# The residual gate as half products, and p's product mixed with the last down group

## The edit

The gate of p is formed as four more frames of seven half products, of kind H, each for two output tiles. The last down group and the product of p become one stage of 48 units in a mixed order (Z). In it ScalarE, VectorE and GpSimd form the operands of the gate, piece by piece: ScalarE scales rows, squares them, rounds high parts and moves p's results out; VectorE adds pairs of down units, forms sums and low parts. The four quarters of two gate tiles stay in PSUM while they are scaled, put through the sigmoid, multiplied by p's product and added to the residual. The final norm is taken in two halves of the frames, and the output is stored in 16 half rows over two queues. The core of the diff, with cuts:

```diff
-ROLES = "XVXWXVX"
-OPERANDS = (0, 1, 2, 5, 4, 6, 3)
-HALVES = (2, 0, 1, 3)
+ROLES = {"U": "XVXWXVX", "H": "XVXVXWX"}
+OPERANDS = {"U": (0, 1, 2, 5, 4, 6, 3), "H": (0, 1, 2, 6, 4, 5, 3)}
+COPY_OF = {"U": {2: 1, 4: 3, 5: 2}, "H": {2: 1, 3: 2, 4: 3}}
+PIECE_HALF = {"U": (1, None, None, 2, 0, 1, 3), "H": (1, None, None, 1, 0, 2, 3)}
...
 UNITS = CH * KT
+Z_PIECES = (("D", 0), ("D", 1), ("E", 0), ("D", 2), ("E", 1), ("D", 3), ("E", 2), ("E", 3))
 FRAMES = [("U", 0), ("U", 1)]
 for _g in range(1, GROUPS - 1):
     FRAMES += [("U", 2 * _g), ("D", _g - 1), ("U", 2 * _g + 1)]
-FRAMES += [("U", FT - 2), ("U", FT - 1), ("D", GROUPS - 2), ("D", GROUPS - 1)]
+FRAMES += [("U", FT - 2), ("U", FT - 1), ("D", GROUPS - 2), ("Z", GROUPS - 1)]
+FRAMES += [("H", FT + _r) for _r in range(KT // 2)]
+MIXED = []
+for _kind in "DDDDDDEDEEDDEDEEDDEEEEEE":
+    _first = sum(_k == _kind for _k, _u in MIXED)
+    MIXED += [(_kind, _first), (_kind, _first + 1)]
 
...
+            def mixed():
+
+                fr = LAST
+                pe.wait_ge(mid_split, FT)
+                pe.wait_ge(p_split, 2)
+                for s, (kind, u) in enumerate(MIXED):
+                    q = fr.piece + Z_PIECES.index((kind, u // 6))
+                    if u % 6 == 0:
+                        pe.wait_ge(piece_split, q + 1)
+                    if s < 8:
+                        pe.wait_ge(ffn_read, fr.read + s - 7)
+                    elif MIXED[s - 8][0] == "D":
+                        pe.wait_ge(ffn_read, fr.read + MIXED[s - 8][1] // 2 + 1)
+                    else:
+                        pe.wait_ge(ple_read, MIXED[s - 8][1] // 2 + 1)
+                    m, c = u // CH, u % CH
+                    out = bank(fr.unit_bank(s), CW)
+                    for b in range(2):
+                        col = slice((2 * (m % 2) + b) * P, (2 * (m % 2) + b + 1) * P)
+                        if kind == "D":
+                            x_h, x_l = (x[mid_slot(2 * fr.n + b)][:, c * CW:(c + 1) * CW] for x in (mid_hi, mid_lo))
+                        else:
+                            x_h, x_l = (x[:, b, c * CW:(c + 1) * CW] for x in (p_hi, p_lo))
+                        pe.matmul(out, piece_hi(q)[:, col], x_h, start=b == 0, stop=False)
+                        pe.matmul(out, piece_hi(q)[:, col], x_l, start=False, stop=False)
+                        mm = pe.matmul(out, piece_lo(q)[:, col], x_h, start=False, stop=b == 1)
+                    mm.then_inc(ffn_done, 1)
+
+            up(0, 0, lows(FFN_LOW, 0, "B11"))
...
+            norm(2, 2, bank(0, CW))
+            up(0, 6, lows(FFN_LOW, 0, "T4"))
             pe.wait_ge(root_done, 2 * CH)
             for fr in FRAME[1:]:
-                if fr.kind == "U":
+                if fr.kind == "D":
+                    down(fr.n)
+                elif fr.kind == "Z":
+                    mixed()
+                elif fr.n == FT:
+                    n = len(FFN_LOW)
+                    up(FT, 0, lows(GATE_LOW, n, "B11"))
+                    up(FT, 1, lows(GATE_LOW, n, "T1"))
+                    up(FT, 2, lows(GATE_LOW, n, "T2"))
+                    pe.wait_ge(ple_read, UNITS // 2)
+                    norm(3, 0, bank(0, CW))
+                    norm(3, 1, bank(1, CW))
+                    up(FT, 3, lows(GATE_LOW, n, "B22"))
+                    pe.wait_ge(root_done, 2 * CH + 1)
+                    norm(3, 2, bank(0, CW))
+                    up(FT, 4, lows(GATE_LOW, n, "T3"))
+                    up(FT, 5, lows(GATE_LOW, n, "B21"))
+                    up(FT, 6, lows(GATE_LOW, n, "T4"))
+                    pe.wait_ge(root_done, 3 * CH)
+                else:
                     for i in range(PRODUCTS):
...
+            def last_norm(name, out, terms):
+
+                half = 0 if name == "L" else HT
+                for c in range(2):
+                    for n, x in enumerate(terms):
+                        mm = pe.matmul(out[:, c * 512:c * 512 + HW], ones[:], x[:, half + c * HW:half + (c + 1) * HW],
+                                       start=n == 0, stop=n == len(terms) - 1)
+                mm.then_inc(norm_done, 1)
+
+            pe.wait_ge(h_acc, sums_upto(KT // 2 - 1, "aR"))
+            pe.wait_ge(h_sq, 2 * KT - 2)
+            last_norm("R", ps[:, 6 * 512:8 * 512], (acc, ple[:, KT - 1, :]))
+            pe.wait_ge(h_sq, 2 * KT)
+            last_norm("L", ps[:, 2 * 512:4 * 512], (acc, ple[:, KT - 2, :], ple[:, KT - 1, :]))
...
+                if fr.before is LAST and fr.opens(i):
+                    banks = [LAST.unit_bank(s) // 2 for s in range(len(MIXED) - 8, len(MIXED))]
+                    s = len(MIXED) - 8 + banks.index(fr.region(i))
+                    if MIXED[s][0] == "E":
+                        pe.wait_ge(ple_read, MIXED[s][1] // 2 + 1)
+                    else:
+                        pe.wait_ge(ffn_read, fr.before.read + MIXED[s][1] // 2 + 1)
+                if fr.kind == "H" and f > FT and i == 0:
+                    pe.wait_ge(h_added, 4 * (f - FT) - 2)
+                if fr.kind == "H" and f > FT and i in (1, 5):
+                    pe.wait_ge(h_acc, sums_upto(f - FT - 1, "aR" if i == 1 else "aL"))
+                if fr.kind == "H" and f > FT and i == 5:
+                    pe.wait_ge(h_added, 4 * (f - FT) - 1)
+                if i in COPY_OF[fr.kind]:
+                    pe.wait_ge(ffn_copied, 3 * f + COPY_OF[fr.kind][i])
+                opens, x = fr.opens(i), OPERANDS[fr.kind][i]
...
+            def ple_out(k):
+
+                s = MIXED.index(("E", 2 * k))
+                b = LAST.unit_bank(s)
+                row = ple[:].rearrange("p k t -> p (k t)")[:, k * 2 * CW:(k + 1) * 2 * CW]
+                act.wait_ge(ffn_done, LAST.event + s + 2)
+                if k >= 9:
+                    act.wait_ge(op_sum, summed2 + max(GATE_SUMS[t + str(i)] for t in ("T1", "T2", "T3") for i in range(2)))
+                act.activation(row.rearrange("p (c n) -> p c n", c=2),
+                               ps[:, b * 512:(b + 2) * 512].rearrange("p (c n) -> p c n", c=2)[:, :, 0:CW], ACT.Copy
+                               ).then_inc(ple_read, 1)
+
+            def scale_row(i):
+
+                act.wait_ge(ffn_read, tile_read(i))
+                act.activation(scaled_row(i), x_res[:, i, :], ACT.Copy, scale=g_col(2, i)).then_inc(y_made, 1)
...
+            high("B11", 1)
+            high("T1", 0)
+            scale_row(1)
+            high("B11", 0)
+            pieces_upto(LAST.piece + 6)
+            square_row(2)
...
+            high("T4", 1)
+            ple_out(4)
+            pieces_upto(gate0 + 1)
+            high("T1", 3)
+            ple_out(5)
+            high("B21", 0)
...
+            def copy_h(r, name, i):
+
+                fr = UP[FT + r]
+                act.wait_ge(ffn_done, fr.event + i + 1)
+                if r > 0:
+                    act.wait_ge(ffn_read, fr.before.read + ORDER.index(name) + 1)
+                elif name == "bR":
+                    act.wait_ge(pool_stored, 32)
+                else:
+                    act.wait_ge(acc_done, 3 * (KT - 1) - 1)
+                act.activation(halves(stage_h[name]), product_out(fr, i), ACT.Copy).then_inc(ffn_copied, 1)
...
+            def sigmoid_h(r, name):
+
+                place = quarter(r, name)[2]
+                if name == "bL":
+                    act.wait_ge(ffn_read, UP[FT + r].read + 4)
+                else:
+                    act.wait_ge(h_scaled, 3 * r + ORDER.index(name) + 1)
+                act.activation(place, place, ACT.Sigmoid).then_inc(h_open, 1)
...
+            def square_h(r, name):
+
+                k, half, place = quarter(r, name)
+                act.wait_ge(h_added, 4 * r + ORDER.index(name) + 1)
+                x = halves(x_res[:, k, half])
+                if k == 0:
+                    act.wait_ge(norm_done, 3 * CH)
+                    act.activation(halves(acc[:, half]), x, ACT.Square).then_inc(h_sq, 1)
+                elif name == "bR" or r == KT // 2 - 1:
+                    act.activation(halves(ple[:, k, half]), x, ACT.Square).then_inc(h_sq, 1)
+                else:
+                    act.activation(place, x, ACT.Square).then_inc(h_sq, 1)
...
+            def gate_sum(name, i):
+
+                k, m, y = GATE_OPERAND[name], HK + i, scaled_row(i)
+                if name in ("T1", "T3"):
+                    dve.wait_ge(y_made, HK + y_order.index(i) + 1)
+                if name in ("T3", "T4"):
+                    dve.wait_ge(ffn_read, tile_read(m))
+                if name == "T1":
+                    op_add(k, i, op_sum_at(k, i), y[:, HT:T], None, y[:, 0:HT], ALU.subtract)
+                elif name == "T3":
+                    op_add(k, i, op_sum_at(k, i), x_res[:, m, HT:T], m, y[:, HT:T], ALU.subtract, 2)
+                elif name == "T2":
+                    dve.wait_ge(op_sum, summed2 + GATE_SUMS[f"T3{i}"])
...
+            def gate_low(name, i):
+
+                k, n = GATE_OPERAND[name], high2 + GATE_HIGH[name + str(i)]
```

(235 more changed lines are left out.)

429 lines of the change are left out of this document (244 added, 185 removed).

## What the kernel has to compute

```python
def trunk_layer(...):
    ...
    x = x + merged @ w_out
    ffn_out, new_conv = conv_ffn(rmsnorm(x, g_ffn), conv_buf, w_up, w_dw, b_dw, w_down)
    x = x + ffn_out
    x = x + (p_i @ w_ple) * jax.nn.sigmoid(rmsnorm(x, g_ple) @ w_ple_gate)
    return x, new_pool, new_k, new_v, new_conv
...
y = rmsnorm(x, g_final)
```

## Baseline

| what | value |
| --- | --- |
| device time, median of 3 | 1570.12 us (1569.95 to 1570.44) |
| profiled execution: its own time, span | 1567.62 us, 1565.8 us |
| PE busy in the span | 1514.5 us (97%) |
| DVE, ACT, POOL busy | 848.2 (54%), 495.6 (32%), 674.3 us (43%) |
| chain that ended last | PE 92%, DVE 4%, issue 2%, DMA 1% |
| granted TensorE clock, mean | 0.991 |

### Profiler output for the unedited kernel

The page is one execution under the profiler, slowest core; times in us unless marked ns, Lnnn a source line. Parts: engine busy times, 40 slices in busy tenths (PEclk is TensorE's granted clock), DMA queues, the critical chain, the costliest instruction groups (busy, mean ns, idle before and its releaser), DMA issues.

```text
span 1565.8 us, 25546 instructions
## 1 busy us (share of the span) xinstructions
PE 1514.5 (97%) x10616; PEld 1471.5 (94%) x10616; DVE 848.2 (54%) x1301; ACT 495.6 (32%) x875; POOL 674.3 (43%) x436
## 2 busy tenths in 40 slices
PE   7999999999999999999999999999999999999992
PEld 7988888889999999998999999999999999998992
DVE  7564444443232136667745647456464574686665
ACT  6025444443100021244332423324233243432211
POOL 2431213223333434346574655646656466623330
PEclk9999999999999999999999999999999999999996
DMA  6310211100111114111111201211012111311102
GB/s 247 131 43 16 71 66 62 35 28 29 40 54 41 42 53 152 41 32 50 55 52 44 69 28 54 61 42 61 28 55 68 41 55 31 103 45 41 41 14 111
DMA packets 37402, 91.33 MB, mean 58 GB/s; under 512 B 5528, under 2 KB 5536, under 8 KB 37160
## 3 DMA queue, kind: packets, MB, share of 16 engines
q1 hardware_dynamic: 34552, 80.95, 15.8%
q10 hardware_dynamic: 2736, 8.76, 1.4%
HBM read 83.00 MB, written 9.83 MB: 59 GB/s over the span
## 4 chain that ended last, share of the span: by engine, by line
PE 92%; DVE 4%; issue 2%; DMA 1%; ACT 0%; POOL 0%; SPq 0%; DVEq 0%; ACTq 0%; POOLq 0%
PE ps L974 28%; PE ps L722 28%; PE ps L998 5%; PE ps L1000 5%; PE ps L999 5%; PE ps L734 5%; PE ps L736 5%; PE ps L735 5%; PE ps L857 2%; PE ps L879 2%; PE ps L831 2%; DVE h_lo L1392 1%; DVE x_res L1952 1%; DVE op_lo L1721 0%; DMA w_raw<-w_stream 0%
## 5 line engine op out<-in xcount | busy, mean ns | idle before, releaser
L642 POOL TENSOR_TENSOR w_hi<-w_raw,zero 128x1024 fp32r<-128x1024 f32 x56 | 106.0, 1892 | 539.7 <-PE ps L722 252.2
L676 POOL TENSOR_TENSOR w_lo<-w_raw,w_hi 128x512 fp32r<-128x512 f32 x154 | 220.9, 1441 | 211.0 <-ACT w_hi L1220 211.0
L974 PE MATMUL ps<-op_hi,w_hi 128*128 128x264 f32 x1232 | 252.3, 286 | 4.9 <-DVE op_lo L1721 2.2
L974 PE MATMUL ps<-op_lo,w_hi 128*128 128x264 f32 x1232 | 252.0, 286 | 0.0
L974 PE MATMUL ps<-op_hi,w_lo 128*128 128x264 f32 x1232 | 251.6, 286 | 0.0
L974 PEld LDWEIGHTS ps<-op_hi,w_hi 128*128 128x128 f32 x1232 | 192.6, 189 | 6.3 <-issue 3.6
L974 PEld LDWEIGHTS ps<-op_lo,w_hi 128*128 128x128 f32 x1232 | 191.8, 189 | 0.0
L974 PEld LDWEIGHTS ps<-op_hi,w_lo 128*128 128x128 f32 x1232 | 191.5, 189 | 0.0
L998 PE MATMUL ps<-mid_hi,w_hi 128*128 128x352 f32 x528 | 170.2, 322 | 0.0
L1000 PE MATMUL ps<-mid_hi,w_lo 128*128 128x352 f32 x528 | 170.0, 322 | 0.0
L999 PE MATMUL ps<-mid_lo,w_hi 128*128 128x352 f32 x528 | 170.0, 322 | 0.0
(11 more groups left out here) (206 smaller groups left out, 2758.5 us busy)
## 6 DMA issues: line engine op xcount, KB each, us to landing
w_raw<-w_stream SPq DMA_DIRECT2D x132, 256.0 KB, 2.8
w_raw<-w_stream SPq DMA_DIRECT2D x58, 512.0 KB, 3.7
x_in<-xT SPq DMA_DIRECT2D x8, 528.0 KB, 7.6
x_res<-xT ACTq DMA_DIRECT2D x8, 528.0 KB, 6.7
o_y<-x_res ACTq DMA_DIRECT2D x8, 528.0 KB, 2.9
bias_lines<-bias_line SPq DMA_DIRECT2D x1, 3072.0 KB
bias_sb<-bias_lines SPq DMA_DIRECT2D x4, 640.0 KB, 6.2
o_v<-vT SPq DMA_DIRECT2D x4, 272.0 KB, 2.1
```

Source lines behind the costliest of these rows:

```text
L642: pool.tensor_tensor(w_hi[k][:], w_raw[k][:], zero[:].broadcast_to([P, KT * P]), ALU.add).then_inc(w_hi_done, 1)
L676: pool.tensor_tensor(piece_lo(q), x, piece_hi(q).bitcast(F32), ALU.subtract).then_inc(piece_split, 1)
L974: mm = pe.matmul(region(fr, i, c), w[:, col], part[OPERANDS[i]][:, b, c * HW:(c + 1) * HW], start=opens and b == 0 and n == 0, stop=b == H ...
```

## On the chip

Run time went down by 1.0%.

The kernel after takes 1553.65 us (median of four runs, 1552.56 to 1555.69) where the kernel before, timed beside it, takes 1570.03 us (1569.62 to 1570.44): 16.4 us less, a ratio of 0.9897, with a 95% interval of 0.9884 to 0.9909. The time was forecast at 1550.5 us, in a range of 1544 to 1559.

A forecast was written before the change was run, and what follows sets the result against it. TensorE was taken to bound the last stages until the last gate product, then a VectorE, ScalarE and store chain. Gains of about 10 us (gate), 1 to 2 (mixing) and 8 (tail) summed to 19.5, giving 1550.5 us, range 1544 to 1559.

The forecast's parts named there:

- Gate products: From the end of p's products to the last gate product: 98.3 us before, 88.5 after, a gain of about 10 us.
- four frames cost 81.5 us of TensorE: Gate stage: a frame of seven half products takes about 20.4 us, as in the up projection, so four take 81.5.
- The later three frames bound by TensorE: Gate frames two to four: other engines need an estimated 10 to 15 us a frame each, less than TensorE's frame.
- 2 us of norm and 5 us of waits in the first frame: First gate frame: 2 us norm matmuls, 5 us waits as T3's last low parts queue on VectorE behind two thirds of a reciprocal.
- the 88.5 forecast: Predicted time of the whole gate stage, set against 98.3 us before: four frames plus the first frame's norm and waits.
- Mixing p with the last down group: Stage ahead of the gate: same matmul count, small pauses at old borders go, VectorE gets operand sums; net gain 1 to 2 us.
- Tail of 24.5 us: After the last gate product: quarter steps, two half reciprocals, sixteen half scalings take about 24.5 us, down from 32.5; gain 8 us.
- The steps of short quarters ahead of the norm: Start of the tail: a quarter's steps of about 0.7 us replace a full gate row and square; no separate gain given.
- The other side: Before the gate: slowed VectorE and ScalarE leave some 44 sums and low parts open, about 30 us, giving 1580 us; slower 0.05.

## Review

### Why the forecast came close, and which steps of it missed

The main cause of the 16.4 us is that a pair of gate tiles takes seven half products where eight plain ones would stand. With one product added back to each of the four frames the kernel took 1565.24 us in place of 1553.65, 11.6 us more, and TensorE's gate stage grew by the whole time of four products. The second is the final norm in halves: with that alone put back to whole rows the kernel took 1560.18 us, 6.5 us more. These two add up to 18.1 us. Some of it is taken back in the gate stage, which gained 8.8 us and not 11.6, as its first two frames took 25.7 and 22.5 us where the last two took 20.7, 6.8 us more, against 4.8 us that the gate before lost around its norm (98.3 us for eight tiles that take 93.5 at the pace of its last seven); a smoother border ahead of the gate adds 2.6. Against these stand 1.7 us ahead of the changed stages, where the matmuls of the down projection start 161.8 ns apart and no longer 160.4: the kernel before, with nothing but its weight buffers and those behind them moved by 1600 bytes, as the change moves them, shows the same spacing.

- **Gate products, a gain of about 10 us.** The trace shows 8.8 us, from 98.3 to 89.5 us. The step that four frames cost 81.5 us of TensorE was nearly right, as the last two frames, 20.7 us each, show.
- **The later three frames bound by TensorE.** That missed for the second, which took 22.5 us; TensorE waited near its end, 1.2 us of it for the residual sum of a quarter. VectorE had itself stood idle for 1.5 us there, for a square that ScalarE made only behind the rounding of a weight piece, and ScalarE had waited 3.2 us for that piece from GpSimd. No run changes that order, so this is read from the trace alone. The third and fourth frame took 20.7 us.
- **2 us of norm and 5 us of waits in the first frame, behind the low parts of T3, the operand of the fifth half product.** The frame took 25.7 us, 5.2 over 20.5, so the sum of 7 was too high, and the place was wrong as far as the trace goes: the wait that shows is 1.92 us for a weight piece that ScalarE rounds only behind the first root. Yet VectorE's queue was the limit next to it. With that piece rounded early the frame became longer, 27.7 us, with 1.76 us of wait for T3's low parts; with the reciprocals cut to 32 columns as well it took 23.6 us. That the four frames came within 1 us of the 88.5 forecast is luck in part: 1.8 us too much in the first stood against some 2 too little in the second.
- **Mixing p with the last down group, 1 to 2 us.** It gave 2.6 us to the end of p's products, and the 1 us above the forecast happens to make up for the 1 us that the gate products fell short by. The forming of operands in steps is worth much more than that: with the gate held back until 24 of its 28 low parts were made, the kernel took 1567.5 us, 13.9 us more, of which the wait is 10.7 and a first frame partly at the lower clock 2.5. The forecast had taken that for granted and put no price on it.
- **Tail of 24.5 us, a gain of 8 us.** This term was mis-sized: the tail took 26.5 us and gained 6.0. The steps of short quarters ahead of the norm were to save time and saved almost none: with the final norm alone back to whole rows the tail took 32.2 us, where it had taken 32.5 before the change. When TensorE ended at 1524.2 us, VectorE still had the quarter ahead to multiply and add, and read the last one only at 1526.1; and a table load of 1.28 us and a root of 0.71 stood before the first reciprocal, which began at 1530.1, 5.9 us after the last product.
- **What was not counted.** The forecast took everything ahead of the last down group as unchanged. The move of the buffers made that part 1.7 us longer (2.0 in ten down groups, less 0.4 ahead of them), about half of the 3.1 us by which the forecast of 1550.5 us was short.
- **The other side.** The forecast's strongest way to a slower kernel, 1580 us, with 30 us of operand work open when the gate begins, did not come about. About 11 us of sums and low parts were open then, as VectorE made them up to 1445.5 us, and they ran under the first three products and the norm behind them. Of 47 us from 1386 to 1433 us VectorE was busy for 41.0, and the first products found their operands ready: the first gate matmul starts at 1434.71 us, right behind the last one of p at 1434.55. Nor are both engines slower beside GpSimd: before the change a pair of VectorE's low parts took 5.71 us beside it, where single ones apart from it took 1.30 each, but ScalarE's rounding of a whole row took 1.18 us with GpSimd at work and without.

On VectorE's slower low parts with the weight piece rounded early: a pair of them that took 2.45 us ran from 1446.96 us, while GpSimd's subtraction of that piece, 2.89 us from 1445.27, was at work. The Trainium skill, "SBUF — State Buffer", section "SBUF: two separate sides", says that VectorE operations with two SBUF inputs and GpSimd operations that read SBUF take turns at a shared port pair, each holding it for the whole instruction. The trace agrees: both instructions came out longer, 2.45 us for a pair against 1.43 and 2.89 against the 1.29 us of such a subtraction when it is alone.

### What to carry to other kernels

Where a stage is bound by TensorE, a product that is left out is worth its whole time only if the operands it needs can be formed under the work ahead of it; here the products gave 11.6 us, and holding the gate back for its operands cost 13.9, the slower clock behind the wait included. A last norm that ends a kernel is worth cutting into halves, so that one half's reciprocal and scaling can start under the other half's norm: 6.5 us here, about 1 us of it at the stores. A wait that the trace puts down to one engine may have a second queue close behind it, so before an order is changed, see when the next engine's work for the same instruction is through. And a change that moves buffers is compared in its untouched stages too, by the starts of their matmuls.

### What the runs showed of the hardware

The reciprocal on VectorE takes 6.75 us for 1056 columns, where a scaling by a column and a row takes 1.31, and 3.45 us for 528: 6.4 to 6.5 ns a column.

With the gate held back for its operands, TensorE waited 10.72 us, up to 1447.14 us. Its granted clock fell to 0.50 within that wait (0.75 on the mean of 1436 to 1447 us) and stayed there until about 1451.7 us, over four us into the products. In the kernel after, the pause of the first frame (norm and 1.92 us of wait) left it at 1.00, while the run with the held-back gate fell to the slower pace a second time behind the same pause, with matmuls of 0.64 us a pair from 1462.3 to 1464.9 us. The Trainium skill, "TensorE: Matmul & The Clock Gate", section "What's actually happening", says that the clock has two levels, 1.2 and 2.4 GHz; the stretches that lie wholly on one side show 0.50 or 1.00.

A move of the weight buffers, and of all that lies behind them, by 1600 bytes put the matmuls of the down groups 1.4 ns further apart from start to start (160.4 to 161.8 ns for 352 columns), while the half products of 264 columns, which read the same weight buffers, kept their pace. The moving rows of the down groups stay where they were. Which address it is, and why, wasn't tried.
